# SyncE waits for the first own columns before it issues the second weight chunk

## What was changed

SyncE issues both halves of A's first chunk as before. Then it waits until the first own columns and the gains have landed, and issues A's second chunk and all that follows it in its order. ScalarE's queue is as before.

```diff
         for j in range(CHUNKS):
+            if j == 1:
+
+                sp.wait_ge(own_loaded[0], 16)
             load_halves(j)
         for j in range(CHUNKS):
             load_b(j)
```

## The program it belongs to

```python
h = rmsnorm(x, norm_pre_g[l])
proj = h @ w_in[l]
u_c, z_c, q, k, v, z_a, g = split_cols(proj)
# conv_branch
a, b = jnp.split(u, 2, axis=-1)
h = a * jax.nn.sigmoid(b)
```

## Baseline

| what | value |
|---|---|
| time, median of 3 runs | 407.5 us (407.33 to 407.69) |
| profiled execution: its own time, and its span | 407.11 us, 405.2 us |
| spans of the eight cores | 403.8 to 405.2 us |
| TensorE matmul busy | 396.3 us, 98% of the span |
| VectorE busy, ScalarE busy | 281.2 us (69%), 196.1 us (48%) |
| granted TensorE clock | 0.996 to 0.999 |
| bytes moved by DMA | 61.97 MB, mean 153 GB/s |
| own columns (ScalarE's queue), median from issue to landing | 9.8 us for 158 KB; 6.9 us for the first, 162 KB |
| A's half chunks, median from issue to landing | 9.3 us for 256 KB |

### Profiler output for the unedited kernel

How to read it: one execution, slowest core, us unless ns; L and a number is a source line. 1 busy time by engine, 2 the same in 40 slices (tenths; PEclk the granted TensorE clock), 3 DMA queues, 4 the chain that set the end, 5 groups by cost and what they waited for, 6 DMA issues and landing times.

```text
span 405.2 us, 5489 instructions; the slowest of 8 cores (403.8 to 405.2 us)
## 1 busy us (share of the span) xinstructions
PE 396.3 (98%) x2075; PEld 338.3 (83%) x2075; DVE 281.2 (69%) x468; ACT 196.1 (48%) x296; POOL 58.6 (14%) x93
## 2 busy tenths in 40 slices
PE   7999999999999999999999999999999999999994
PEld 7999989888787888888888888888888888789783
DVE  2867998999999689636414154267876789988342
ACT  3856977738564362265044262122254757865120
POOL 0002102482120000300012030100001021323000
PEclk9999999999999999999999999999999999999999
DMA  7999883656878596100285411120123442574011
GB/s 176 316 334 326 258 302 133 233 184 186 256 252 221 200 287 202 59 2 0 36 335 200 130 53 52 53 78 0 28 78 129 126 135 79 189 194 188 3 53 52
DMA packets 23474, 61.97 MB, mean 153 GB/s; under 512 B 2572, under 2 KB 7960, under 8 KB 23320
## 3 DMA queue, kind: packets, MB, share of 16 engines
q1 hardware_dynamic: 22296, 60.31, 46.1%
q10 hardware_dynamic: 1152, 1.30, 1.3%
HBM read 55.31 MB, written 4.20 MB: 147 GB/s over the span
## 4 chain that ended last, share of the span: by engine, by line
PE 78%; DVE 12%; issue 4%; ACT 2%; DMA 2%; POOL 1%; DVEq 0%; POOLq 0%; ACTq 0%
PE banks L1753 45%; PE banks L1865 16%; DVE conv_out L1266 6%; PE banks L1992 4%; PE banks L1972 4%; PE banks L1835 4%; PE banks L1782 4%; DVE w_lo L1181 3%; DMA w_raw<-w_early 2%; DVE x_parts L1181 1%; POOL o_eps L1157 1%; DVE keys L1313 1%; ACT scores L1026 1%; DVE scores L1362 1%; ACT probs_t L1036 1%
## 5 line engine op out<-in xcount | busy, mean ns | idle before, releaser
L1753 PE MATMUL banks<-kv_hi,x_parts 128*128 128x512 f32 x320 | 98.6, 390 | 0.0
L1753 PEld LDWEIGHTS banks<-kv_hi,x_parts 128*128 128x128 f32 x320 | 59.9, 188 | 12.3
L1753 PE MATMUL banks<-kv_lo,x_parts 128*128 128x512 f32 x160 | 62.3, 389 | 0.0
L1865 PE MATMUL banks<-x_parts,kv_hi 128*128 128x512 f32 x192 | 59.5, 391 | 0.0
L1266 DVE SCALAR_TENSOR_TENSOR conv_out<-conv_in,small_all,conv_out 128x256 f32<-128x256 f32 x120 | 49.0, 474 | 0.0
L1181 DVE TENSOR_TENSOR w_lo<-w_raw,w_hi 128x1024 fp32r<-128x1024 f32 x36 | 43.2, 1217 | 7.5 <-ACT w_hi L791 5.2
L791 ACT CAST w_hi<-w_raw 128x1024 fp32r<-128x1024 f32 x32 | 32.8, 1050 | 19.6 <-DMA w_raw<-w_early 19.5
L1865 PEld LDWEIGHTS banks<-x_parts,kv_hi 128*128 128x128 f32 x192 | 35.8, 188 | 7.5
L1865 PE MATMUL banks<-x_parts,kv_lo 128*128 128x512 f32 x96 | 37.4, 389 | 0.0
L1753 PEld LDWEIGHTS banks<-kv_lo,x_parts 128*128 128x128 f32 x160 | 30.0, 188 | 6.2
L1753 PE MATMUL banks<-w_hi,own_hi 128*128 128x512 f32 x80 | 31.8, 398 | 0.2 <-DVE w_lo L1181 0.2
(11 more groups left out here) (182 smaller groups left out, 747.0 us busy)
## 6 DMA issues: line engine op xcount, KB each, us to landing
w_raw<-w_early SPq DMA_DIRECT2D x32, 512.0 KB, 5.7
x_raw<-x_cols SPq DMA_DIRECT2D x16, 512.0 KB, 4.4
late_raw<-w_late SPq DMA_DIRECT2D x12, 512.0 KB, 4.7
kv_raw<-w_early SPq DMA_DIRECT2D x8, 512.0 KB, 14.0
rows_early<-x_rows SPq DMA_DIRECT2D x8, 512.0 KB, 5.6
rows_late<-x_rows SPq DMA_DIRECT2D x8, 512.0 KB, 6.1
w_raw<-w_early SPq DMA_DIRECT2D x8, 256.0 KB, 9.3
b_raw<-w_early SPq DMA_DIRECT2D x4, 512.0 KB, 14.6
```

The costliest lines, as they stand in the source:

```text
L1753: done = nc.tensor.matmul(out, a, w, start=first and part == 0, stop=last and part == 2)
L1865: done = nc.tensor.matmul(out.rearrange("p (a b n) -> p a b n", a=2, b=2), w[:, k, cols], x, start=k == 0 and part == 0, stop=k == KD - 1 ...
```

## Forecast, written ahead of the run

The prediction took two landings to bound the start, with TensorE busy for 98% of the span afterwards. From 407.5 us, 0.8 us gained less a 0.4 us wait gave 407.1 us, range 405.6 to 409.0 us.

## Measured

The kernel now needs 0.78% more time.

With the wait the kernel takes 410.81 us (median of 6 runs, 410.46 to 411.24), against 407.6 us before (6 runs, 407.28 to 408.26). The ratio is 1.0078, with a 95% interval of 1.0066 to 1.009: slower by about 3.2 us. The profiled execution took 410.92 us. The measured time lies outside the predicted range of 405.6 to 409.0 us.

The account below looks back on a forecast made before the run.

Parts of the forecast that it names:

- The landings of the first half chunk and the first own columns bound the start: At the start: first half chunk lands 6.75 us after issue, own columns release VectorE at 7.68 us; gains largely reach the end.
- With six half chunks out of the way: At the start: first own columns and first half chunk land 0.5 to 1 us earlier, first product at about 7.5 us, 0.8 us gained.
- The second chunk, issued at about 7 us, lands near 11.5 us: In A: issued when the own columns land instead of at about 1.9 us, the chunk makes TensorE wait about 0.4 us.
- The sum: Whole kernel: 0.8 us gained at the start less 0.4 us of waiting, so 0.4 us gained, 407.5 to 407.1 us.
- A slack of 0.73 us ahead of the second chunk's first product: In A: first half cast by ScalarE at 10.77 us, used at 12.10 us, leaving 0.73 us after the 0.60 us cast.
- B is not stopped: At B: its last low part is done at 26.3 us, some microseconds before use, so B should not stop TensorE.
- The strongest way to the other side: At the start: own columns no earlier, at 7.6 us; second chunk lands at 14.4 us, TensorE loses 2.9 us, 410.4 us.

## Looking back

### Why the prediction was wrong

The main cause: the wait puts two transfers in a row ahead of the second weight chunk of A, the first group of columns. On core 6, where the first own columns land late before and after the change, these land after 6.80 us, and the chunk, issued only then, 5.73 us behind them, at 13.3 us. TensorE stops and reaches the chunk 1.96 us later than before, and then does the 72 products of A that are left in 12.17 us in place of 10.60 us, at a lowered clock. Together that is 3.53 us at the start of B, the next group, and 3.6 us at the end. With the wait moved one chunk later, so that the second chunk went out at once again, the kernel took 407.6 us, the time before.

Point by point:

- *The landings of the first half chunk and the first own columns bound the start, and a shift there reaches the end.* That a shift reaches the end is right: each core's span grew by what its start of B was put off, 3.6 us for 3.53 us on core 6, 1.0 us for 1.06 us on core 5. That the landings bound the start held on four of the eight cores; on the other four the columns had landed at 4.8 to 5.3 us, and the idle products held TensorE until 7.2 to 7.7 us.
- *With six half chunks out of the way, the first own columns and the first half chunk land 0.5 to 1 us earlier, worth 0.8 us.* This step failed. On the cores with late own columns these came at 7.25 to 7.68 us before and at 7.33 to 7.55 us after; on core 6 the first product moved from 8.27 to 8.14 us, 0.13 us. The transfers were no emptier: 255 GB/s from 4 to 8 us on that core, after 220 GB/s. A reading that fits is that the half chunks held back had been queued behind the first chunk, which still shared the way with the other own columns: with half of those held back too, the first own columns came at 4.6 to 6.9 us. On cores with early own columns (4.8 to 5.3 us before, 4.6 to 4.9 us after) an earlier landing had little to give, for the idle products.
- *The second chunk, issued at about 7 us, lands near 11.5 us, about 4.5 us later, and costs 0.4 us.* This step failed too: the landing was mis-sized. It takes 5.5 to 7.2 us from its issue, and on core 6 it lands at 13.3 us. The prediction priced bytes by a rate, 220 GB/s, doubled that for the own columns beside it, and added 2 us for the way, for which it had no row. With half of the own columns held back the way was 2.6 to 5.1 us, so the sharing with them took more than the 1.2 us allowed for it. The Trainium skill, "DMA: Bandwidth & Descriptors", section "Latency and other measured facts", puts a fixed cost of about 2 us on a transfer, most of it the confirmation that the data has landed; with 1.2 us for 256 KB at 220 GB/s that gives an estimate of 3.2 us. All ways in the changed kernel were longer, and two of the eight with half of the own columns held back were shorter (2.6 and 2.9 us), so the measured ways decide.
- *The sum.* The prediction's own figures don't give a wait of 0.4 us: a landing at 11.5 us and a cast of 0.60 us make the chunk ready at 12.1 us, where an order that starts 0.8 us earlier wants it at 11.3 us. That is a wait of 0.8 us, and the sum would have been 407.5 us, no gain.
- *A slack of 0.73 us ahead of the second chunk's first product.* The row is read rightly, but it counts from the end of the cast. On core 6 the half chunk had landed at 9.86 us and its cast, behind other work of ScalarE, began at 10.77 us; so its landing could move by about 1.6 us (an estimate from these rows, 0.91 and 0.73 us) before TensorE stopped. It moved by 3.41 us.
- *The clock.* The prediction had no term for it, though it forecast a wait of TensorE. After the gap the granted clock stood at 0.50 to 0.52, the lower of the two levels, 1.2 GHz, on four of the eight cores (gaps of 1.75 to 2.73 us), and stayed whole on the other four (0.76 to 2.02 us). With eight idle products in the gap the clock stayed at 1.00 on all eight, the 72 products took 10.67 us again on the slowest core, and the time fell to 409.62 us, 1.2 us below the changed kernel. The Trainium skill, "TensorE: Matmul & The Clock Gate", Part 1, has the throttled clock as the default that activity releases; the 0.52 after a stop and the 1.00 with the filler agree.
- *B is not stopped.* Right: on core 6 its last low part was done at 26.63 us, after 26.29 us before, although its issue began 5 us later, and B follows A without a gap. What was issued late behind the second chunk cost nothing that these runs show.
- *The strongest way to the other side*, own columns no earlier and the second chunk 6.75 us on its way, for 410.4 us, has the right mechanism, and its time is close to the 410.81 us measured; that it is so close is partly luck. Its delay of 2.9 us was, on core 6, a shorter one of 1.96 us and 1.57 us of clock that it did not have. It stood on 6.75 us for a transfer of this size at this time, a row that should have been in the sum itself; any slowdown over 0.2% was given a chance of 0.27.

### What to carry to other kernels

Holding a transfer back until another has landed costs a whole issue-to-landing time, which is read from a row of the same size in the same stretch and not made up from bytes over a rate; here it was about 6 us, where the landing had some 1.6 us of slack. Order transfers by the queue, and wait only ahead of what has slack enough: the same wait one chunk later cost nothing measurable, but gained nothing either and left a stop of 0.96 us on one core. A stop of TensorE is to be priced with what the clock may take afterwards, here almost as much again (1.57 us behind 1.96 us).

### What the runs showed of the hardware

In the profiles of the kernel before and after, the cores fall into two groups by when the first own columns land, about 4.6 to 5.3 us or about 7.2 to 7.7 us, and a core is not always in the same one: core 2 had them at 4.83 us before and at 7.44 us after. In every one of the five profiles of this case, each pair of neighbouring cores (0 and 1, 2 and 3, 4 and 5, 6 and 7) has one core that gets them 0.8 to 3.0 us before the other. With half of the own columns held back the two groups run together (4.6 to 6.9 us), but each pair still has its earlier core. That points to something that the two cores of a pair share; what it is, and what decides which one is first, was not tried. In the changed kernel the late cores have spans of 407.2 to 409.1 us and the early ones 405.0 to 405.7 us, but for core 7, which was early and whose clock fell (407.4 us).

Gaps of nearly the same length kept the clock on one core (2.02 us) and lowered it on another (1.96 us).
